# TensorE adds the identity to W in span 1's scan, and ScalarE evicts X and its transpose

**Trace summary.** How to read it: one execution, slowest core, us unless ns; L and a number is a source line. 1 busy time by engine, 2 the same in 40 slices (tenths; PEclk the granted TensorE clock), 3 DMA queues, 4 the chain that set the end, 5 groups by cost and what they waited for, 6 DMA issues and landing times.

```text
span 3554.5 us, 56410 instructions
## 1 busy us (share of the span) xinstructions
PE 3304.1 (93%) x24502; PEld 2868.6 (81%) x24502; DVE 2863.3 (81%) x3400; ACT 1038.2 (29%) x1127; POOL 983.3 (28%) x516
## 2 busy tenths in 40 slices
PE   8999999899889996688999889999999999999998
PEld 6889987788778886644888877888888888888887
DVE  3885645499899769966699877888998989999998
ACT  2552223111122001100000443434344444444443
POOL 0000000012411332223122003344444445454452
PEclk9999999999989999898999999999999999999999
DMA  3442225588888997689788668899999999999996
GB/s 136 143 143 89 86 79 201 196 336 310 304 322 339 400 408 253 235 314 389 282 330 334 229 242 309 347 386 384 381 389 384 378 378 386 389 393 393 397 403 265
DMA packets 177271, 1071.93 MB, mean 302 GB/s; under 512 B 16256, under 2 KB 49152, under 8 KB 49408
## 3 DMA queue, kind: packets, MB, share of 16 engines
q0 software_dynamic: 73728, 536.90, 38.8%
q1 hardware_dynamic: 100992, 514.64, 37.9%
q10 hardware_dynamic: 2304, 16.78, 1.1%
HBM read 1047.29 MB, written 20.97 MB: 301 GB/s over the span
## 4 chain that ended last, share of the span: by engine, by line
PE 45%; DVE 35%; DMA 9%; issue 7%; ACT 3%; POOL 1%; DVEq 0%; SPq 0%; ACTq 0%
PE bank L712 11%; DVE acc L1394 8%; DVE gath L1388 7%; PE bank L748 4%; PE bank L973 4%; DMA gath<-in_peer_u,pick_i 3%; PE bank L1010 3%; PE bank L1012 3%; PE bank L1011 3%; PE bank L708 2%; PE bank L709 2%; PE bank L710 2%; DVE ring_r L1839 2%; PE bank L982 2%; PE bank L984 2%
## 5 line engine op out<-in xcount | busy, mean ns | idle before, releaser
L1926 POOL DMA_INDIRECT gath<-in_peer_v,pick_i x256 | 643.1, 2512 | 886.9 <-DVE acc L1394 788.5
L712 PE MATMUL bank<-hT,ring 128*128 128x256 f32 (+1 forms) x3680 | 811.8, 381 | 6.3 <-ACT hT L1115 3.0
L1926 POOL DMA_INDIRECT gath<-in_peer_u,pick_i x256 | 340.0, 1328 | 1622.9 <-DVE dots L1388 886.7
L712 PEld LDWEIGHTS bank<-hT,ring 128*128 128x128 f32 x3680 | 696.0, 190 | 111.7 <-ACT hT L1115 3.2
L1388 DVE CUSTOM_DVE_ANT_0 gath<-gath,h 128x2048 f32<-128x2048 f32 x256 | 583.2, 2291 | 82.7 <-DMA gath<-in_peer_u,pick_i 77.2
L1394 DVE SCALAR_TENSOR_TENSOR acc<-gath,gates,acc 128x2048 f32<-128x2048 f32 x256 | 600.6, 2346 | 7.7 <-DMA gath<-in_peer_v,pick_i 4.7
L982 PE MATMUL bank<-h_r,S_r 128*128 128x256 f32 x1664 | 473.0, 284 | 36.2 <-DVE S L1879 17.6
L983 PE MATMUL bank<-hT_r,S_r 128*128 128x256 f32 x1664 | 469.5, 282 | 0.0
L1010 PE MATMUL bank<-S_r,yT_r 128*128 128x512 f32 x1024 | 402.4, 393 | 26.5 <-DVE ring_r L1839 12.6
L1012 PE MATMUL bank<-S_r 128*128 128x512 f32 x1024 | 400.2, 391 | 0.0
L1329 ACT ACTIVATE S_r<-ring 128x2048 fp32r<-128x2048 f32 x142 | 270.4, 1911 | 286.3 <-PE bank L1012 103.2
(11 more groups left out here) (317 smaller groups left out, 5358.5 us busy)
## 6 DMA issues: line engine op xcount, KB each, us to landing
ring<-in_w_in SPq DMA_DIRECT2D x96, 1024.0 KB, 4.9
ring<-in_peer_uT SPq DMA_DIRECT2D x84, 1024.0 KB, 9.8
ring<-in_peer_v SPq DMA_DIRECT2D x78, 1024.0 KB, 8.2
ring<-in_wq SPq DMA_DIRECT2D x64, 1024.0 KB, 6.1
ring<-in_w_out SPq DMA_DIRECT2D x32, 1024.0 KB, 6.3
ws<-in_peer_v SPq DMA_DIRECT2D x24, 1024.0 KB, 8.1
ws<-in_peer_uT SPq DMA_DIRECT2D x22, 1024.0 KB, 10.9
S<-in_peer_v SPq DMA_DIRECT2D x22, 1024.0 KB, 7.5
```

Of the source, the lines that this page charges most:

```text
L712: mm = pe.matmul(banks[i % 4][:, 0:n], ring[:, slot, k * P:(k + 1) * P], rhs(k), start=(k == 0), stop=(k == KT - 1))
L1926: pool.indirect_dma_start(gath[:, slot, :], None, A[("peer_u", "peer_v")[table]], bass.IndirectOffsetOnAxis(ap=pick_i[:, b, k:k + 1], axis ...
```

**Old kernel.**

- time of the profiled execution: 3556.33 us
- its span in the profile: 3554.5 us
- TensorE (PE) busy: 3304.1 us, 93%
- VectorE (DVE) busy: 2863.3 us, 81%
- ScalarE (ACT) busy: 1038.2 us, 29%
- matmuls of the small steps, all scans, the largest group (L748): x3712, 227 ns mean, 151.5 us busy
- span 1's scan, 1344 to 1522 us of the span (178 us): PE 128.8, DVE 165.7, ACT 26.1 us busy
- granted TensorE clock in that stretch: 0.90 of full speed

**Computes.**

```python
def step(state, inp):
    r_t, w_t, k_t, v_t, kk_t, a_t = inp
    sa = jnp.einsum('bhvk,bhk->bhv', state, -kk_t)
    state = (state * w_t[:, :, None, :]
             + sa[..., None] * (kk_t * a_t)[:, :, None, :]
             + v_t[..., None] * k_t[:, :, None, :])
    y_t = jnp.einsum('bhvk,bhk->bhv', state, r_t)
    return state, y_t

for each of the PEER picks:
    act = jax.nn.gelu(jnp.einsum('pd,pkd->pk', xt, u)) * gt
    vv = jnp.take(v_tab, it, axis=0)
    out += act * vv
```

**Modification.** For span 1 only, X and X_T move from the evictions of VectorE to those of ScalarE, which copies and adds nothing. To make up for the sum, each W step of span 1 gets a second term, the product of the 64x64 identity with itself, so that its bank holds I + W and the steps X and X_T give X(I + W) and (I + W)^T X_T whole. The lists of evictions are now made once for each span. Span 0 is as before.

```diff
-BY_ACT = ("B_t", "K_t", "V_t", "W", "rhs", "SA", "Y")
-
-ACT_STEPS = [(c, {"mean": "squares", "var": "root"}.get(name, name), l) for c, name, l in ORDER
-             if name in BY_ACT + ("mean", "var")]
-def dve_ops():
+BY_ACT = [("B_t", "K_t", "V_t", "W", "rhs", "SA", "Y"), ("B_t", "K_t", "V_t", "W", "X", "X_T", "rhs", "SA", "Y")]
+
+ACT_STEPS = [[(c, {"mean": "squares", "var": "root"}.get(name, name), l) for c, name, l in ORDER
+              if name in by_act + ("mean", "var")] for by_act in BY_ACT]
+def dve_ops(by_act):
...
-        if name in BY_ACT:
+        if name in by_act:
...
-DVE_OPS = dve_ops()
+DVE_OPS = [dve_ops(by_act) for by_act in BY_ACT]
...
-                        mm = pair_mm(bank, [cols(M_b[q])], [cols(X[q])])
+                        if span == 0:
+                            mm = pair_mm(bank, [cols(M_b[q])], [cols(X[q])])
+                        else:
+                            mm = pair_mm(bank, [cols(M_b[q]), lambda h: c_("eye")], [cols(X[q]), lambda h, _: c_("eye")], 2)
...
-                    if name not in BY_ACT:
+                    if name not in BY_ACT[span]:
...
-                        dst = {"B_t": B_t[q], "K_t": K_t[q], "V_t": V_t[q], "W": W_b[q], "rhs": rhs_b, "SA": SA_b}[name]
+                        dst = {"B_t": B_t[q], "K_t": K_t[q], "V_t": V_t[q], "W": W_b[q], "X": X[q], "X_T": X_T[q], "rhs": rhs_b, "SA": SA_b}[name]
                     act.activation(dst, src, ACT.Copy).then_inc(scan_act, 1)
```

More of the change, by code:

```diff
@@ L562, in scan_done @@
         def scan_done(span, c, name, l=0):
-            if (c, name, l) in ACT_STEPS:
-                return scan_act, span * len(ACT_STEPS) + ACT_STEPS.index((c, name, l)) + 1
-            return scan_dve, span * len(DVE_OPS) + max(i for i, o in enumerate(DVE_OPS) if o[1:] == (c, name, l)) + 1
+            if (c, name, l) in ACT_STEPS[span]:
+                return scan_act, span * len(ACT_STEPS[0]) + ACT_STEPS[span].index((c, name, l)) + 1
+            return scan_dve, span * len(DVE_OPS[0]) + max(i for i, o in enumerate(DVE_OPS[span]) if o[1:] == (c, name, l)) + 1
         def scan_bank(span, i):
@@ L1606, in _ @@
                 conv_steps(tiles_first(span))
-                step = chain(scan_dve, span * len(DVE_OPS))
+                step = chain(scan_dve, span * len(DVE_OPS[0]))
                 bufs = chunk_buffers(span)
@@ L1613, in _ @@
                 k_before = 0
-                for what, c, name, l in DVE_OPS:
+                for what, c, name, l in DVE_OPS[span]:
                     if name == "M":
```

**Effect.** Change in run time: +0.29%.

The changed kernel is slower by 0.3%: 3567.4 us, median of 15 runs, against 3554.6 us, median of 15 runs, for the kernel before, a ratio of 1.0029 with a 95% interval of 1.0016 to 1.0041. Single runs lie up to 11 us from their median for the kernel before and up to 15 us for the changed one, so the ratio, and not one pair of runs, carries the verdict. The two profiled spans are 3554.5 and 3567.1 us, 12.6 us apart.

What follows compares the result with a forecast made beforehand. The prediction took VectorE as the levels' bound before and TensorE after; 7.5 us saved per pair, less 2 us for the clock, made 11 us over two pairs: 3548 us, range 3541 to 3556.

Steps and rivals of the forecast that it cites:

- VectorE bounds the levels, and the change takes 25 us off it: Levels of span 1's scan: VectorE paces them; removing 36 sums takes 25 us of its work, leaving 6.9 us a level.
- TensorE becomes the bound, a level costs 7.7 us: Levels of span 1's scan: eight TensorE steps' worth replace six, so a level takes 7.7 us instead of 9.8.
- Behind the fourth level about 20 us, unchanged: Scan's stretch from W4 to dS: already limited by TensorE and its waits, it stays near 20 us.
- Half clock costs 2 us a pair: Scan stretches where TensorE's clock is not full: slow steps once hidden behind VectorE now cost 2 us a pair.
- Nothing behind the scan gives it back: After span 1's scan: rows, loads and order are unchanged and wait for the scan, so the 11 us saving stays.
- The other side was TensorE at half clock throughout, 3580 us: Rival in the levels: half clock makes a level some 15 us, kernel near 3580 us; slower by over 0.2%, chance 0.05.

**Why the prediction was wrong.**

The main cause: once VectorE no longer holds TensorE back, TensorE uses up its instructions, small matmuls and their weight loads, faster than they arrive while gathers of 1 MB fill the DMA engines. It then stands still, up to 2.6 us at a time, after 126 or 127 matmuls or twice that; in the scan such pauses took 20.3 us against 4.2 us before. The second term of 16 small matmuls in each of 20 W steps, 64 instructions a step, was paid on top, and the two together cost more than the relief of VectorE gave. With gathers of 64 bytes a partition in place of 8 KB, and the scale of their dot products set to zero, but with the same instructions, the pauses fell to 0.8 us and the scan to 172.1 us, against 204.2 with full gathers. With the identity added by one wide matmul, the same work in 4 instructions, the kernel took 0.9981 of before (0.9967 to 0.9996); as changed it took 1.0029 (1.0016 to 1.0041). With the second term left out the pauses stayed, 20.8 us, and the kernel took 0.9966 of before.

- **VectorE bounds the levels, and the change takes 25 us off it.** Right: its busy time fell by 23.5 us, and in the scan it was idle for 50 us in place of 13.
- **TensorE becomes the bound, a level costs 7.7 us.** This step failed: the sum put the supply of instructions at nothing. It was right as work. The first W steps of the five levels of the first pair stood 7.5, 7.5, 10.5 and 11.6 us apart in the changed kernel, 37.2 us in all, and 37.2 us in the kernel before too (9.3 us a level, where the sum had 9.8), where about 7.5 us less was forecast. With small gathers the four distances were 7.5 us each, 30.0 us in all. I took the distance of 0.94 us between steps from rows where TensorE waited for VectorE in between; it holds while the code is there, and is not kept up over 512 instructions a level beside the gathers.
- **No term stood for the supply of code.** The trace of the kernel before had the sign. Its chain had a pause inside a run of matmuls at 1397.46 us, where TensorE worked without waiting for VectorE. The next pause, at 1399.93, is the wait for the state, so not every pause called issue is one for code:

```profile
1393.14 4.32 PE bank L748 x136
1397.46 1.55 issue
1399.01 0.92 PE bank L748 x23
1399.93 1.56 issue
```

- **Behind the fourth level about 20 us, unchanged.** About right: from the first W of the last level to the scaling of the state it was 19.0 us before and 20.9 us in the changed kernel. In sum the first pair reached the scaling of the state 73.9 us after the scan's start, 2 us later than before. With small gathers it got there after 62.2 us, against 71.4 in the kernel before with small gathers: 9 us less, about what was forecast for an undisturbed pair.
- **Half clock costs 2 us a pair.** Too small as a term against undisturbed levels: for the same matmuls TensorE was busy 157.1 us in the changed kernel and 143.8 us with small gathers, 13.3 us more at a granted clock of 0.86 against 0.90. But the clock was no worse for a matmul than in the kernel before, 157.1 us for 4177 records and 132.9 us for 3535, 37.6 ns each in both. Longer stretches at half clock follow some pauses (1391 to 1400 us, where 32 matmuls took 1.99 us and 160 took 6.34, 4.98 at full clock), but the kernel with the wide matmul had 0.87 with 9.9 us of pauses, so how much of the clock the pauses caused is open.
- **Nothing behind the scan gives it back.** Nothing speaks against it: the rest of the kernel was 1.7 us shorter, well within the 18 us by which that part differs between profiled executions.
- **The other side was TensorE at half clock throughout, 3580 us.** The time moved that way, but not for that reason: the mean clock of the scan fell by 0.03 only, and the direction came from the supply of code.

Without the gathers' bytes the forecast holds: 172.1 us of scan against 187.3, 15 us less, where the sum before its clock term said 15. That its clock term was not needed there is luck in part, as the kernel with small gathers had the shorter busy time for a matmul, 34.5 ns against 37.1 in the kernel before with small gathers.

**What to carry to other kernels.**

Before work moves to TensorE in small matmuls, count instructions as well as time: here 256 instructions, 128 small fp32 matmul records with their weight loads, last 3.9 us, and that was too fast beside a DMA load of 230 to 350 GB/s. Look in the trace for issue pauses at equal counts of instructions where the engine runs free, and take away those that the program's own waits explain; in this case the rest foretold what happened once the engine that held TensorE back was relieved. Here a constant that every small tile needs was better added by one wide matmul into the bank than tile by tile, 0.9981 of before against 1.0029.

**What the runs showed of the hardware.**

- A TensorE instruction stream comes in pieces of 16 KB and some 256 instructions (5 more packets for 1280 more instructions), and a late piece shows as an issue pause of up to 3.4 us that can fall in the middle of a step. The pieces aren't late at once: 667 matmuls ran without a pause before the first one, and later two pieces at times had one pause between them. That suggests a small stock ahead of the engine; its size was not measured.
- The delay depends on other traffic: 3.9 us of pauses at 5 GB/s, 23.4 us at 232 GB/s, same code, of which 3.1 us in both are no matter of code. The transfer of a piece took about 1.1 us in both. The Trainium skill, DMA: Bandwidth & Descriptors, "Queues, rings and completion order", says that a DMA engine takes its queues in turn, a whole packet at a time; code that waits its turn behind the gathers would fit that, but the runs here show only the dependence, not the order inside an engine.
- Pauses don't decide the time by themselves. With the second term left out TensorE paused 23.9 us in the scan and the kernel was still faster than before, at 24.9 us less busy time than in the changed kernel.
